# Mixture of experts: single-block experts at the end of the order, outputs added as whole rows

### What does this kernel compute?

```python
def moe(h, w_router, b_router, w1, b1, w2, b2):
    logits = xf @ w_router + b_router
    top_val, top_idx = lax.top_k(logits, TOP_K)        # 4 of 32
    gates = jax.nn.softmax(top_val, axis=-1)
    ...
    def expert_block(args):
        tok, e = args
        xb = xf[tok]
        act = clamped_swiglu(xb @ w1[e] + b1[e])
        return act @ w2[e] + b2[e]
    y = lax.map(expert_block, ...) * buf_g[:, None]
    out = jax.ops.segment_sum(y, buf_tok, num_segments=T)   # added to the tokens' rows

h = h + moe(rmsnorm(h, ffn_norm), ...)
h = rmsnorm(h, final_norm)
```

### Which lines change?

Two changes in one. In the order, an expert with fewer than two blocks (other than experts 0 and 1) gets 96 added to its key, so that it stands behind all others. And a block's outputs are laid out as 32 rows of 1024 values in place of 128 rows of 256: `acc` has one row per token, the eviction is four operations on 32 partitions each, and the scatter has 32 indices. To make room, `xT` has one buffer in place of two.

```diff
-        acc = nc.dram_tensor("accd", [Q * T + P, QD], F32, kind="Internal").ap()
+        acc = nc.dram_tensor("accd", [T + SLOTS, D], F32, kind="Internal").ap()
...
-        xT = [turned(2 * QD), turned(3 * QD)]
-        gat = [work[:, 4 * QD:5 * QD], work[:, 5 * QD:6 * QD]]
-        actT = turned(6 * QD)
+        xT = turned(2 * QD)
+        gat = [work[:, 3 * QD:4 * QD], work[:, 4 * QD:5 * QD]]
+        actT = turned(5 * QD)
+        yb = [work[b * SLOTS:(b + 1) * SLOTS, 6 * QD:10 * QD] for b in range(2)]
...
-            sp.dma_start(acc[Q * T:Q * T + P, :], h[:, 0, 0:QD]).then_inc(h_out, 16)
+            sp.dma_start(acc[T:T + SLOTS, :], h[0:SLOTS, 0, :]).then_inc(h_out, 16)
...
-                sp.dma_start(fh[:, t, :], token_tile(acc, t)).then_inc(x_in[t], 16)
+                sp.dma_start(fh[:, t, :], acc[t * P:(t + 1) * P, :]).then_inc(x_in[t], 16)
...
-                pool.wait_ge(y_ready, 2 * n + 2)
+                pool.wait_ge(y_ready, 5 * n + 5)
...
-                    ap=sidc[:, b:b + 1], axis=0), in_=yb[b], in_offset=None,
+                    ap=sidc[0:SLOTS, b:b + 1], axis=0), in_=yb[b], in_offset=None,
...
             step(nc.vector.memset(place[0:2, 0:1], 0.0))
+            step(nc.vector.tensor_scalar(place[:, 10:11], nblk, 2.0, 3.0 * NE, ALU.is_lt, ALU.mult))
+            step(nc.vector.memset(place[0:2, 10:11], 0.0))
...
             step(nc.vector.tensor_tensor(place[:, 5:6], place[:, 3:4], place[:, 4:5], ALU.add))
+            step(nc.vector.tensor_tensor(place[:, 5:6], place[:, 5:6], place[:, 10:11], ALU.add))
...
+                nc.vector.tensor_scalar(c6[:, 8:9], c6[:, 5:6], ca[:, C_R:C_R + 1], ca[:, C_R:C_R + 1],
+                                        ALU.mult, ALU.subtract).then_inc(list_step, 1)
...
-                dve.wait_ge(list_ready, n + 1)
-                nc.vector.tensor_copy(sidx[:, bass.ds(n, 1)], gidx[:, b:b + 1]).then_inc(idx_kept, 1)
+                nc.vector.tensor_tensor(sidx[:, bass.ds(n, 1)], c6[:, 6:7], c6[:, 8:9], ALU.subtract)\
+                    .then_inc(idx_kept, 1)
...
-                nc.vector.tensor_scalar(yb[b], PS[:, 4, 0:QD], gates[:, bass.ds(n, 1)], None, ALU.mult)\
-                    .then_inc(y_ready, 1)
+                for c in range(Q):
+                    rows = slice(c * SLOTS, (c + 1) * SLOTS)
+                    nc.vector.tensor_scalar(yb[b][:, c * QD:(c + 1) * QD], PS[rows, 4, 0:QD],
+                                            gates[rows, bass.ds(n, 1)], None, ALU.mult).then_inc(y_ready, 1)
```

More of the change, by code:

```diff
@@ L55 @@
 HID_LIMIT, HID_ALPHA = 7.0, 1.702
-C_ID, C_SLOT, C_EXP, C_D, C_B = 0, 128, 160, 161, 162
-NCA = 163
+C_ID, C_SLOT, C_EXP, C_D, C_B, C_R = 0, 128, 160, 161, 162, 163
+NCA = 164
 T_TRI, T_ONE, T_IE, T_IG, T_THR = 0, 128, 256, 288, 288 + NG
@@ L91, in shape_constants @@
     a[:, C_B] = spare
+    a[:, C_R] = T + np.arange(P) % SLOTS
     b = np.zeros((P, NCB), np.float32)
@@ L255, in build @@
         g6 = sb("g6", [P, TT, NE, 6], BF16)
-        yrow = sb("yb", [P, 2 * QD])[:, :]
-        yb = [yrow[:, 0:QD], yrow[:, QD:2 * QD]]
+        osq = sb("osq", [P, P])[:, :]
         g6c = sb("g6c", [P, TT, 6], BF16)
@@ L271, in build @@
         sidc = sb("sidc", [P, 2], I32)
-        c6 = sb("c6", [P, 8])
+        c6 = sb("c6", [P, 9])
         sm = sb("sm", [P, 50])
@@ L382, in _ @@
                 sp.wait_ge(h_ready, 2 * (t + 1))
-                sp.dma_start(token_tile(acc, t),
+                sp.dma_start(acc[t * P:(t + 1) * P, :],
                              h[:, t, :]).then_inc(h_out, 16)
@@ L630, in diff_squares @@
                     act.wait_ge(osq_done, i)
-                act.activation(yrow[:, 0:P], oall[:, i, :], ACT.Square,
+                act.activation(osq, oall[:, i, :], ACT.Square,
                                accum_out=ssd[:, i:i + 1]).then_inc(osq_done, 1)
@@ L672, in xT_copy @@
                 act.wait_ge(xT_done, n + 1)
-                act.activation(xT[b], PS[:, 7, 0:QD].rearrange("p (j n) -> p j n", j=2), ACT.Copy)\
+                act.activation(xT, PS[:, 7, 0:QD].rearrange("p (j n) -> p j n", j=2), ACT.Copy)\
                     .then_inc(xT_ready, 1)
@@ L1018, in slot_rows @@
                 nc.vector.tensor_copy(c6[:, 0:6], PS[:, 5, 0:6]).then_inc(list_step, 1)
-                dve.wait_ge(list_step, 4 * n + 1)
+                dve.wait_ge(list_step, 5 * n + 1)
                 nc.vector.tensor_scalar(c6[:, 6:7], c6[:, 4:5], float(P), c6[:, 3:4], ALU.mult, ALU.add)\
@@ L1023, in slot_rows @@
                                         ALU.mult, ALU.add).then_inc(list_step, 1)
+                nc.vector.tensor_scalar(c6[:, 8:9], c6[:, 5:6], ca[:, C_R:C_R + 1], ca[:, C_R:C_R + 1],
+                                        ALU.mult, ALU.subtract).then_inc(list_step, 1)
                 nc.vector.tensor_scalar(gates[:, bass.ds(n, 1)], c6[:, 0:1], c6[:, 1:2], c6[:, 2:3],
                                         ALU.add, ALU.add).then_inc(list_step, 1)
-                dve.wait_ge(list_step, 4 * n + 4)
+                dve.wait_ge(list_step, 5 * n + 5)
                 nc.vector.tensor_scalar(gidx[:, b:b + 1], c6[:, 6:7], float(Q), c6[:, 7:8], ALU.mult, ALU.add)\
                     .then_inc(list_ready, 1)
-                dve.wait_ge(list_ready, n + 1)
-                nc.vector.tensor_copy(sidx[:, bass.ds(n, 1)], gidx[:, b:b + 1]).then_inc(idx_kept, 1)
+                nc.vector.tensor_tensor(sidx[:, bass.ds(n, 1)], c6[:, 6:7], c6[:, 8:9], ALU.subtract)\
+                    .then_inc(idx_kept, 1)
             def hidden(n, b):
@@ L1359, in up @@
                         last = mm(PS[group(c), b, :].rearrange("p (a n) -> p a n", a=2),
-                                  xT[b][:, k % 2, group(k // 2)], w[:, k, :, c, :], start=k == 0, stop=False)
+                                  xT[:, k % 2, group(k // 2)], w[:, k, :, c, :], start=k == 0, stop=False)
                     if k % 2 == 1:
```

### What did one profiled run look like?

The page is one execution under the profiler, slowest core; times in us unless marked ns, Lnnn a source line. Parts: engine busy times, 40 slices in busy tenths (PEclk is TensorE's granted clock), DMA queues, the critical chain, the costliest instruction groups (busy, mean ns, idle before and its releaser), DMA issues.

```text
span 1565.5 us, 35915 instructions
## 1 busy us (share of the span) xinstructions
PE 1394.4 (89%) x13214; PEld 668.2 (43%) x13215; DVE 539.4 (34%) x1945; ACT 308.9 (20%) x577; POOL 306.4 (20%) x451
## 2 busy tenths in 40 slices
PE   4999988887992899989999999999969899998783
PEld 2655633345451344434544444444424344444231
DVE  3010122367236333423433433433423234333234
ACT  3001034534011111212112111211211112111111
POOL 5300000000000222222222222222213122222121
PEclk9999989997895999999999999999989999999897
DMA  9410030021434889999999999896999999999994
GB/s 319 121 42 0 0 108 0 0 111 54 161 149 186 341 350 414 410 421 411 412 407 410 415 407 413 349 414 233 410 419 415 420 411 411 417 412 416 413 408 138
DMA packets 67680, 459.75 MB, mean 294 GB/s; under 512 B 8420, under 2 KB 19300, under 8 KB 34884
## 3 DMA queue, kind: packets, MB, share of 16 engines
q1 hardware_dynamic: 51316, 436.63, 68.0%
q0 software_dynamic: 15952, 22.36, 6.3%
q10 hardware_dynamic: 384, 0.38, 0.1%
HBM read 440.83 MB, written 18.51 MB: 293 GB/s over the span
## 4 chain that ended last, share of the span: by engine, by line
PE 76%; DMA 13%; DVE 5%; ACT 2%; issue 2%; SPq 1%; POOL 0%; DVEq 0%; POOLq 0%; ACTq 0%
PE PS L1359 31%; PE PS L1386 16%; DMA sb_arena<-in_w 12%; PE PS L1127 4%; PE PS L1257 4%; PE PS L1133 4%; PE PS L1396 2%; PE PS L1130 2%; PE PS L1131 2%; PE PS L1153 1%; PE PS L1187 1%; PE PS L1334 1%; PE PS L1241 1%; PE PS L1366 1%; PE PS L1402 1%
## 5 line engine op out<-in xcount | busy, mean ns | idle before, releaser
L1359 PE MATMUL PS<-sb_arena,sb_work 128*32 128x512 f32 x5184 | 594.4, 608 | 52.9 <-DMA sb_arena<-in_w 47.3
L1359 PEld LDWEIGHTS PS<-sb_arena,sb_work 128*32 128x32 f32 x5184 | 181.7, 112 | 411.7 <-issue 333.6
L1386 PE MATMUL PS<-sb_arena,sb_work 128*32 128x256 f32 x5184 | 297.3, 381 | 4.5
L1036 DVE TENSOR_SCALAR sb_work<-PS 128x256 f32<-128x256 f32 x81 | 34.4, 425 | 558.0 <-PE PS L1366 558.0
L1386 PEld LDWEIGHTS PS<-sb_arena,sb_work 128*32 128x32 f32 x5184 | 171.9, 110 | 106.1 <-issue 19.3
L470 POOL TENSOR_TENSOR sb_sm<-sb_sm 128x1 f32<-128x1 f32 x85 | 16.3, 192 | 944.4 <-DVE sb_gidx L1027 944.4
L691 ACT ACTIVATE sb_work<-PS 128x256 f32<-128x256 f32 x81 | 31.1, 384 | 837.9 <-PE PS L1396 837.9
L479 POOL DMA_INDIRECT accd<-sb_yb,sb_sidc x81 | 129.9, 1604 | 18.3 <-issue 9.7
L1006 DVE TENSOR_SCALAR sb_slots<-sb_ca,sb_b,sb_rk 128x128 bf16<-128x128 f32 x344 | 96.1, 360 | 66.5 <-issue 65.7
L689 ACT ACT_TABLE_LOAD x81 | 103.9, 1283 | 1.4
L471 POOL DMA_INDIRECT sb_work<-xfd,sb_gidx x85 | 85.8, 1009 | 14.2 <-issue 5.2
(11 more groups left out here) (255 smaller groups left out, 1283.9 us busy)
## 6 DMA issues: line engine op xcount, KB each, us to landing
sb_arena<-in_w SPq DMA_DIRECT2D x192, 2048.0 KB
sb_arena<-in_w_in SPq DMA_DIRECT2D x6, 2048.0 KB, 21.7
sb_arena<-in_x SPq DMA_DIRECT2D x8, 512.0 KB, 7.3
sb_arena<-in_w_out SPq DMA_DIRECT2D x2, 2048.0 KB, 10.3
accd<-sb_arena SPq DMA_DIRECT2D x4, 512.0 KB, 7.5
xfd<-sb_arena SPq DMA_DIRECT2D x4, 512.0 KB, 5.6
sb_arena<-accd SPq DMA_DIRECT2D x4, 512.0 KB, 5.0
out<-sb_arena SPq DMA_DIRECT2D x4, 512.0 KB, 2.7
```

The costliest lines, as they stand in the source:

```text
L1359: last = mm(PS[group(c), b, :].rearrange("p (a n) -> p a n", a=2), xT[b][:, k % 2, group(k // 2)], w[:, k, :, c, :], start=k == 0, stop=False)
L1386: last = mm(PS[group(n), 4, 0:QD], actT[:, k % 2, group(k // 2)], w[:, k, n * QD:(n + 1) * QD], start=False, stop=k == KT - 1)
```

### What were the times without the change?

| | |
|---|---|
| time, median of 3 runs | 1567.0 us (1562.5 to 1567.65) |
| the profiled execution's own time | 1567.33 us |
| its span in the profile | 1565.5 us |
| TensorE busy (PE) | 1394.4 us, 89% |
| VectorE (DVE), ScalarE (ACT), GpSimd (POOL) busy | 539.4, 308.9, 306.4 us |
| expert blocks (executions of line 1047) | 81 |
| weight queue (q1): moved, share of 16 DMA engines | 436.63 MB, 68.0% |
| gathers and scatters (q0): packets, moved, share | 15952, 22.36 MB, 6.3% |
| waits of `up` (line 1359) for weights, by the costliest groups | 47.3 us |

### Did it help?

Change in run time: +1.5%.

The changed kernel takes 1587.82 us (median of four runs, 1585.02 to 1590.67) against 1564.75 us before, run beside it (four runs): ratio 1.015, 95% interval 1.0128 to 1.0172. It is slower by 23 us.

A forecast was written before the change was run, and what follows sets the result against it. TensorE blocks (11.78 us) and the double-buffered weight stream (31.7 us per expert) bound the kernel; last load near 1555 against 1527 us, then 3 us of work instead of 14, gave +17 us: 1583 us, range 1569 to 1593.

The forecast's parts named there:

- two streams of work set the time: Expert loop: TensorE at 11.78 us per block runs beside the weight stream at about 31.7 us per expert.
- the four single-block experts stood between heavy ones and that, moved last, they stand behind six experts of two blocks, where nothing gives time back: Expert order: singles at places 5, 17, 19, 21 between experts of three to five blocks move behind six two-block experts.
- TensorE's 27 us of early waits go: Expert loop before place 22: TensorE loses its waits, about 27 us, but the stream then idles among neighbouring heavy experts.
- twelve loads would be left at 1175 us in place of eleven and end near 1555 us: Weight stream near 1175 us: twelve experts to load, not eleven; at 31.7 us they end near 1555, against about 1527.
- about 3 us of TensorE work follow the last load, where 14 did before, in all +17 us: Kernel's end: after the last load only a single block's end, about 3 us, against 14 before; net +17 us.
- the four evictions cost about 1.4 us once, at the end: Output of a block: four evictions instead of one cost about 1.4 us, exposed once at the end; other DVE work has slack.
- whole rows may ease the stream by a few us: Row scatter: fewer descriptors may ease the weight stream by a few us; strongest contrary case 2 us per expert, faster 0.08.
- The sum: Whole kernel: new order stepped forward by time per block and per load, +17 us; 1583 us predicted, slower 0.84.

### Why was the prediction right?

The main cause of the slowdown is that the weight stream falls about one load behind. There are two weight buffers, so an expert's load waits until the expert two places earlier has had its last block. Among neighbouring experts of three and more blocks loads then start 35 to 47 us apart, though one takes 30 to 32 us, and the stream stands still; a single-block expert between them had let its successor's load start early. Moving the single-block experts out from between the heavy ones (three blocks and more), with nothing else changed, gave 1585.5 us against 1566.2, and by 1175 us the stream had moved about 11 MB less than in the old order (12 MB in the full change), close to one expert's load of 12.6 MB. From then on it runs at 411 to 422 GB/s to the end. With only a quarter of each load transferred, and all matmuls run, the new order took 991.0 us from the first expert block to the end of the span; the old order with half of each load, in which no wait for weights was left, took 992.5 us.

- **That two streams of work set the time**, TensorE at 11.78 us a block and the weights at about 31.7 us an expert: held. Blocks of the new order still start 11.78 us apart (1232.05 and 1243.83). After 1175 us the new order's loads took 31.7 us each ((1544.61 - 1175.20) / 11.67 loads); taken apart, experts of two blocks were served every 31.3 us and single-block ones every 30.4.
- **That the four single-block experts stood between heavy ones and that, moved last, they stand behind six experts of two blocks, where nothing gives time back**, read from the times at which loads were released: held but for the count. In the new order five experts of two blocks stand in a row ahead of the singles, and the sixth is ahead of one of three blocks: the loads released at 1234.15, 1258.26, 1293.05, 1317.13 and 1341.04 us are two, three, two and two blocks apart, and the three experts behind these, the last before the singles, have two blocks each. The sum does not use this count.
- **That TensorE's 27 us of early waits go**: held; the old order's waits before the heavy experts ran out came to 27.6 us, and in the new order the first was at 1354 us. They came back at the end: 60.9 us in all against 47.3.
- **That twelve loads would be left at 1175 us in place of eleven and end near 1555 us**: held; the first of the twelve was released at 1175.20 us, the last quarter of the last w1 was used from 1544.61, and the last `down`, which needs the 4 MB of w2 behind it, started at 1554.47.
- **That about 3 us of TensorE work follow the last load, where 14 did before, in all +17 us**: held; the last `down` took 3.7 us and ended 16.3 us later than in the old order (1558.1 against 1541.8).
- **That the four evictions cost about 1.4 us once, at the end**: close; the way from the end of the last `down` to the end of the span grew by 1.6 us, from 23.7 to 25.3 (25.3 with the row scatter alone, 23.9 with the order alone). They showed a second time: the block's expert selector comes behind them on VectorE, and TensorE waited 0.95 us for it ahead of the last `down`.
- **That whole rows may ease the stream by a few us**: not to be seen. The row scatter alone gave 1565.3 us against 1566.2 (ratio 0.9975 to 1.0016), though it halved the queue's packets (15952 to 8176).
- **The sum**: 1583 us was forecast, 16 us over the 1567.0 us it started from; 1587.8 was measured, 23 us over the 1564.75 us beside it. The spans of the profiled executions differ by 17.9 us, close to what the steps add up to (17 and 1.4); the other 5 us are in executions that were not profiled, and their cause stays open. The changed kernel's runs spread from 1585.0 to 1590.7. Two executions of the old order with the row scatter, whose programs are alike up to there (one with whole loads, one with half loads behind it), reached the first expert block 7 us apart (505.3 and 498.7 us), so some microseconds of any such pair can belong to the part ahead of the experts.

What would have misled is the end alone. That a single-block expert stands last with its load exposed is not by itself the loss: with four experts of two blocks moved behind the singles, so that the order ended as the old one did, the kernel took 1598.4 us, 11 us more than the change, and its last weights were in use from 1541.97 us, no later. What counts is what the stream had lost before 1175 us.

### What carries over to other kernels?

This is one kernel with one set of block counts, so what follows is a way to look and not a law. Where a double-buffered weight stream and the compute have nearly the same total (here 81 blocks x 11.78 us = 954 us and 30 loads x 31.7 us = 951 us), put short groups beside long ones: a short group lets its successor's load start early, and the long one hides it. Count how long the stream stands still; waits of the compute engine early on may be the price of a stream that seldom stops, and taking them away by reordering moved them to the end here, where more of them came back (60.9 us in place of 47.3). To price a new order, step it forward with two figures of the profile, time per block and time per load, and look at when the last load lands and what must follow it.

### What did the runs show of the hardware?

A VectorE eviction on 32 partitions took as long as one on 128: 479 ns against 478 for 256 elements each, so four of them took four times as long. The Trainium skill, "VectorE: DVE Perf Modes" (Why `tensor_reduce` can't reduce along partition axis), says that each of the 128 partition lanes is an independent pipeline along the free dimension; the trace agrees.

The evictions and scatters by line, first of the kernel before, then of the kernel after:

```profile
L1047 DVE TENSOR_SCALAR sb_yb<-PS,sb_gates 128x256 f32<-128x256 f32 x81 | 38.7, 478 | 0.8 <-PE PS L1386 0.8
...
L479 POOL DMA_INDIRECT accd<-sb_yb,sb_sidc x81 | 129.9, 1604 | 18.3 <-issue 9.7
```

```profile
L1055 DVE TENSOR_SCALAR sb_work<-PS,sb_gates 32x256 f32<-32x256 f32 x324 | 155.3, 479 | 12.8 <-PE PS L1394 0.8
...
L480 POOL DMA_INDIRECT accd<-sb_work,sb_sidc x81 | 111.0, 1371 | 12.6 <-issue 1.1
```

GpSimd's part of a scatter of 32 indices was 1371 ns against 1604 for 128 indices, with four times as many bytes behind each index: a quarter of the indices saved 15%, so in these two shapes most of it does not go with their number.
